# GpSimd makes the low half of every sixth expert weight tile

## What was changed

Tiles whose number c in the turn (3 to 26; the number runs three ahead of the position in the order) leaves 5 when divided by 6 get their low half from GpSimd: c = 5, 11, 17 and 23, which are gate 5, up 3, gate 1 of the next expert and down 4. The other twenty stay with VectorE. GpSimd counts its tiles in a semaphore of its own, and whoever needs a tile (TensorE for the product, SyncE for reusing the slot) waits on the semaphore of the engine that makes it.

```diff
+        PER_POOL = 6
+
+        def of_pool(c):
+
+            return c % PER_POOL == PER_POOL - 1
+
+        def n_pool(c):
+
+            return c // PER_POOL
+
+        def after_lo(eng, b, c):
+
+            if of_pool(c):
+                eng.wait_ge(lo_pool, b * (NCH // PER_POOL) + RAW + n_pool(c + 1))
+            else:
+                eng.wait_ge(lo, b * (NCH - NCH // PER_POOL) + RAW + c + 1 - n_pool(c + 1))
...
-                        sp.wait_ge(lo, b * NCH + place(i) + (2 if first_next else 1))
+                        after_lo(sp, b, place(i + (1 if first_next else 0)) - RAW)
...
-                    pe.wait_ge(lo, b * NCH + RAW + c + 1)
+                    after_lo(pe, b, c)
...
+            @block.gpsimd
+            def _(pool):
+                bound = pool.value_load(table[0:1, NBLK + 1:NBLK + 2], min_val=NE, max_val=NBLK)
+
+                def split_lo(b, c):
+                    pool.wait_ge(hi, b * NCH + c + 1)
+                    pool.tensor_tensor(wl[:, c % RING], raw[:, c % RAW], f(wh[:, c % RING]), ALU.subtract
+                                       ).then_inc(lo_pool, 1)
...
+                def body(b):
+                    for i in range(NCH):
+                        if of_pool(place(i)):
+                            split_lo(b, place(i))
+
+                turns(pool, body, bound)
+
             @block.vector
             def _(dve):
                 dve.nop().then_inc(lo, RAW)
+                dve.nop().then_inc(lo_pool, RAW)
...
                 def split_lo(b, c):
+                    if of_pool(c):
+                        return
                     dve.wait_ge(hi, b * NCH + c + 1)
                     dve.tensor_tensor(wl[:, c % RING], raw[:, c % RAW], f(wh[:, c % RING]), ALU.subtract
                                       ).then_inc(lo, 1)
```

More of the change, by code:

```diff
@@ L1177, in phase_experts @@
         x_in, x_t, x_hi, x_lo = sem("x_in"), sem("x_transposed"), sem("x_hi"), sem("x_lo")
-        hi, lo, used = sem("w_hi"), sem("w_lo"), sem("chunk_used")
+        hi, lo, used, lo_pool = sem("w_hi"), sem("w_lo"), sem("chunk_used"), sem("w_lo_of_pool")
         sg_ok, h_ok, h_t, h_hi, h_lo = sem("silu_ready"), sem("h_ready"), sem("h_transposed"), sem("h_hi"), sem("h_lo")
```

## The program it belongs to

```python
def expert_block(args):
    xblk, e = args
    h = jax.nn.silu(xblk @ w_gate[e]) * (xblk @ w_up[e])
    return h @ w_down[e]

yb = lax.map(expert_block, (xb, block_e)).reshape(P, D)
```

## Baseline

| what | value |
|---|---|
| time, median of 3 runs | 2240.03 us (2237.47 to 2240.47) |
| span of the profiled execution | 2235.9 us |
| TensorE matmul busy, whole span | 1928.3 us (86%) |
| VectorE busy | 1558.6 us (70%), of it low halves of expert tiles 895.7 us (774 of 1219 ns) |
| ScalarE busy | 1223.2 us (55%), of it high halves of expert tiles 751.4 us (774 of 1052 ns) |
| GpSimd busy | 172.1 us (8%) |
| in the experts, 1000 to 1100 us: TensorE, VectorE, ScalarE, GpSimd busy | 96.94, 86.75, 80.77, 0.00 us |
| there: granted clock, DMA share | 1.00, 0.98 at 376 GB/s |
| from the first matmul of one tile to that of the next without a wait | 1.36 us (1004.67 to 1006.03) |
| raw tiles, issue to landing, 900 to 1250 us | 5.8 to 7.4 us (medians) |

### Its profile

One profiled execution on the slowest core, in us unless ns is written; L12 is line 12 of the kernel. 1 busy time (PEld: TensorE's weight loads), 2 busy tenths in 40 slices (PEclk: granted clock), 3 DMA queues, 4 the chain that ended last, 5 costly groups with the idle time before them and its releaser, 6 DMA issues. The chain is left out here.

```text
span 2235.9 us, 29673 instructions
## 1 busy us (share of the span) xinstructions
PE 1928.3 (86%) x8577; PEld 1528.8 (68%) x8577; DVE 1558.6 (70%) x1845; ACT 1223.2 (55%) x1486; POOL 172.1 (8%) x215
## 2 busy tenths in 40 slices
PE   6699999999697499999999991788399999999992
PEld 1578687777586377777777770567277777777772
DVE  4775757485424488888888886224388888888885
ACT  4223121313311378787888883222288888878783
POOL 0013131232100100000000001000100000000002
PEclk9799999999797699999999995897599999999996
DMA  9365747465622699999999983130699999999994
GB/s 340 125 217 159 244 122 258 145 218 157 236 96 96 231 362 375 375 379 375 380 366 385 365 329 131 48 114 22 234 376 365 382 370 380 375 376 379 376 378 157
DMA packets 194658, 603.53 MB, mean 270 GB/s; under 512 B 21912, under 2 KB 33320, under 8 KB 193981
## 3 DMA queue, kind: packets, MB, share of 16 engines
q1 hardware_dynamic: 170474, 519.66, 62.3%
q10 hardware_dynamic: 13540, 46.16, 5.2%
q0 software_dynamic: 10608, 37.28, 5.1%
HBM read 550.03 MB, written 52.99 MB: 270 GB/s over the span
## 5 line engine op out<-in xcount | busy, mean ns | idle before, releaser
L1362 DVE TENSOR_TENSOR moe_wl<-raw,moe_wh 128x1024 fp32r<-128x1024 f32 x774 | 895.7, 1219 | 151.8 <-ACT moe_wh L1302 147.0
L1302 ACT ACTIVATE moe_wh<-raw 128x1024 fp32r<-128x1024 f32 x774 | 751.4, 1052 | 21.0 <-PE moe_pg L324 20.6
L322 PE MATMUL moe_pg<-moe_wh,moe_xh 128*128 128x512 f32 x524 | 213.7, 408 | 31.9 <-DVE moe_wl L1362 31.9
L322 PE MATMUL moe_pd<-moe_wh,moe_hh 128*128 128x512 f32 x512 | 208.1, 407 | 4.5 <-DVE moe_wl L1362 0.9
L322 PE MATMUL heads_pj<-heads_wh,hTh 128*128 128x512 f32 (+1 forms) x512 | 198.1, 387 | 14.5 <-DVE heads_rt L730 9.2
L323 PE MATMUL moe_pg<-moe_wl,moe_xh 128*128 128x512 f32 x524 | 206.3, 394 | 0.0
L324 PE MATMUL moe_pg<-moe_wh,moe_xl 128*128 128x512 f32 x524 | 206.2, 394 | 0.0
L322 PE MATMUL moe_pu<-moe_wh,moe_xh 128*128 128x512 f32 x512 | 202.5, 395 | 0.0
L324 PE MATMUL moe_pd<-moe_wh,moe_hl 128*128 128x512 f32 x512 | 200.3, 391 | 0.0
L323 PE MATMUL moe_pd<-moe_wl,moe_hh 128*128 128x512 f32 x512 | 200.0, 391 | 0.0
L324 PE MATMUL moe_pu<-moe_wh,moe_xl 128*128 128x512 f32 x512 | 199.6, 390 | 0.0
(11 more groups left out here) (264 smaller groups left out, 2967.8 us busy)
## 6 DMA issues: line engine op xcount, KB each, us to landing
raw<-in_moe_w_gate_dram SPq DMA_DIRECT2D x262, 512.0 KB, 6.2
raw<-in_moe_w_up_dram SPq DMA_DIRECT2D x256, 512.0 KB, 5.8
raw<-in_moe_w_down_dram SPq DMA_DIRECT2D x256, 512.0 KB, 7.4
head_raw<-in_w_mod_dram SPq DMA_DIRECT2D x80, 512.0 KB, 4.5
moe_xb<-xs_scr ACTq DMA_DIRECT2D x36, 512.0 KB, 6.8
ys_scr<-moe_yb ACTq DMA_DIRECT2D x34, 512.0 KB, 7.5
head_raw<-in_ret_w_in_dram SPq DMA_DIRECT2D x32, 512.0 KB, 5.1
xs_scr<-heads_zero POOLq DMA_DIRECT2D x25, 512.0 KB, 7.2
```

The lines of the kernel that those rows point to most:

```text
L322: pe.matmul(out, lhs[0], rhs[0], start=start, stop=False)
L1302: act.activation(wh[:, c % RING], raw[:, c % RAW], ACT.Copy).then_inc(hi, 1)
L1362: dve.tensor_tensor(wl[:, c % RING], raw[:, c % RAW], f(wh[:, c % RING]), ALU.subtract).then_inc(lo, 1)
```

## Timing with the edit

The kernel now needs 1.8% more time.

The changed kernel took 2280.95 us (median of 4 runs, 2277.26 to 2283.61) against 2238.93 us of the kernel before (4 runs, 2237.47 to 2240.47): 42.0 us more, a ratio of 1.0182 with a 95% interval of 1.0167 to 1.0197. The span of the profiled execution is 2275.2 us against 2235.9.

The account below looks back on a forecast made before the run. It took a loop between TensorE and ScalarE as the bound, with VectorE off the path. Added GpSimd latency of 0.2 to 1.2 us per turn, taken as 1.1 over 32 turns, gave 35 us: 2275 us, range 2243 to 2320.

Parts of the forecast that it names:

- The bound: Two expert phases: a loop between TensorE and ScalarE sets the end, not VectorE, which waits 45.0 us for ScalarE's high halves.
- relief for VectorE: Expert loop: the 4.9 us per turn taken from VectorE (4 tiles of 1.22 us) are off the path.
- the failed step: Second gate tile of the next expert: GpSimd's low half just arrives in time, so no wait was counted there.
- The two late tiles: Third gate and fifth down tile: GpSimd delivers after TensorE wants them, new waits of 0.4 to 0.9 and 0 to 0.5 us.
- GpSimd's tile at 2.4 to 2.9 us: Four tiles per turn: 1024 columns on GpSimd take some 2.4 to 2.9 us, against 1.2.
- a new wait of 0.4 to 0.9 us at gate 5: Third gate tile: wanted at 1025.3, delivered at 1025.7 to 1026.2; about 0.2 us absorbed two tiles on.
- 0 to 0.5 us at down 4: Fifth down tile: high half ready at about 1012.9, wanted by TensorE at 1015.5, a wait of 0 to 0.5 us.
- The size: Whole expert loop: 0.2 to 1.2 us per turn times 32, 6 to 38 us; 1.1 us or 35 us taken.
- The upper part of the latencies: Sum per turn: 1.1 us taken from 0.2 to 1.2, because both engines read the same tiles at once.

## Review

### Why the prediction was right, and what it missed

The main cause of the slowdown is that two low halves come later from GpSimd than they came from VectorE, in the one loop that sets the time. With GpSimd making only the third gate tile of the turn (gate 5) and the fifth down tile (down 4), the kernel took 2272.21 us against 2237.90, and a turn 37.32 us against 36.26: 1.06 of the 1.30 us per turn that the full change costs.

**The bound.** The prediction said that the time is set by a loop between TensorE and ScalarE, with VectorE off it, so that relief for VectorE brings nothing. That held for the amount of VectorE's work, though not for the moment at which a single tile of it is done, as the failed step below shows. VectorE went on waiting for ScalarE (50.6 us from 900 to 1250 us, 45.0 us before), and TensorE's old wait at the turn's first gate tile stayed (1.31 us before, 1.34 after). With GpSimd making only the fourth up tile (up 3), one VectorE tile less per turn and no new wait, the kernel took 2240.07 us, a ratio of 0.9999 (0.9987 to 1.0011).

**The two late tiles.** It put GpSimd's tile at 2.4 to 2.9 us, against 1.2 us on VectorE; they took 2.7 to 3.2. It expected a new wait of 0.4 to 0.9 us at gate 5, of which 0.2 would be absorbed by the wait two tiles on; measured 0.80 us, and with this tile alone 0.59 us per turn (2254.79 us). The wait two tiles on is indeed gone. It expected 0 to 0.5 us at down 4 (its own times, reckoned as at gate 5, give 0 to 0.4); measured 0.55 us of wait, and with this tile alone 0.46 us per turn (2253.98 us). Both together cost the sum of both. The delay at gate 5 came back in full (0.80 less 0.19 for the wait that went away), that at down 4 to more than four fifths, as forecast: there is hardly any slack in the loop behind them.

What the prediction did not see is where that time comes from. In each of the 128 tiles of the changed kernel a VectorE tile was in progress when GpSimd's started, and GpSimd's tile ended 2.25 to 2.28 us after the end of that VectorE tile. With 0.42 us left, at gate 5, it took 2.68 us; with 0.61 us left, at down 4, 2.88 us. So the recorded times contain a wait for VectorE. How long a tile of 1024 columns takes undisturbed no run shows. Of GpSimd's 512-column instructions in the kernel before, one group took 1.28 to 1.29 us each. The other took 1.26 to 1.74 us; one of 1.74 us ended 1.15 us after the VectorE instruction in progress, so 0.13 us of its own time ran within the wait. With the same 0.13 us, an undisturbed tile of 1024 columns would take about 2.4 us (an estimate). Of the 0.80 us at gate 5 about 0.3 would then be the wait behind VectorE, and of the 0.55 us at down 4 nearly all. So the size that the prediction took fitted in part by luck: the mean of 1520 ns from which it had its upper end already held such waits.

**The step that failed.** The prediction counted the second gate tile of the next expert (gate 1) as free, because GpSimd's tile arrives just in time, and took VectorE as relieved by 4.9 us per turn. In the changed kernel GpSimd's tile does arrive in time there (0.08 us before TensorE starts on it). But VectorE's next tile, which started 0.9 us after GpSimd's, lasted 2.88 us instead of 1.22, the product h, which VectorE makes next, came late, and TensorE waited 0.34 and 0.18 us ahead of the transposes of h. That goes with a cost of 0.24 us per turn in the full change (37.56 us against 37.32 with VectorE making gate 1 and up 3 again), about 8 of the 42 us. The relief never existed as busy time: VectorE's low halves took 919.9 us in 646 tiles against 895.7 us in 774. With GpSimd making only gate 1, a turn cost 0.81 us more (2264.62 us), since there its tile was 0.58 us late on top: 1.0 us of a VectorE tile were left when it started, and it took 3.27 us. That the two engines hold each other up, whatever the data, was shown by a GpSimd subtraction of the same shape on three tiles of its own, which no one reads and no engine waits for: 2301.4 us (one run), 1.96 us more per turn, and four VectorE tiles in 6.83 us instead of 4.63.

The Trainium skill has this on the page "SBUF — State Buffer", section "SBUF: two separate sides": VectorE instructions with two SBUF inputs and GpSimd instructions that read SBUF take a shared pair of ports in turn, whole instructions at a time. By that rule the held tile ends one tile's time after GpSimd; the trace agrees (1.08 us after, where a tile alone takes 1.22). In the other direction it agrees as well: whether 0.42 or 1.0 us of the VectorE tile were left, GpSimd's tile ended 2.25 to 2.28 us after it, so its recorded time grows by the whole of what was left.

**The size.** The prediction took 1.1 us per turn, 35 us, 2275 us; measured were 1.30 us per turn and 42.0 us, 2280.95 us, inside its range of 2243 to 2320. Its 1.1 us are the two late tiles, which together measured 1.06; the sum has no term for h, and its top of 1.2 us per turn, 38 us, was passed. The range held the result because it was drawn wider than the sum. The upper part of the latencies was taken because both engines read the same tiles at once. That the engines disturb each other was right, but separate tiles conflict just as well, and the two delays were not reckoned: VectorE's tile behind GpSimd's, and GpSimd's behind VectorE's.

Added up from single tiles the loss would have been 1.86 us per turn (0.59 + 0.81 + 0.46 + 0). It is less because gate 1 costs less beside gate 5. Gate 5's delay makes ScalarE wait 0.55 us before it copies the transposes of x, and VectorE catches up in that time; so 0.43 us instead of 1.0 us of its tile are left when GpSimd starts on gate 1, and that tile takes 2.70 instead of 3.27 us and is in time.

### What to carry to other kernels

Work taken from an engine that was itself waiting brought nothing here; before work moves to a slower engine, look in the timeline at how long after the input's arrival the consumer wants each tile. Here 2.7 to 2.9 us against 1.2 cost time at two positions of the turn. At a third (up 3) even 3.05 us were free, as TensorE came to the tile 0.24 us after it was ready. And an elementwise GpSimd instruction beside VectorE instructions that read two SBUF tensors didn't run in parallel with them here: count its duration as a hold of VectorE and what is left of VectorE's instruction as a delay of GpSimd's, and keep it away from the VectorE instruction that others wait for.

### What the runs showed of the hardware

- The hold goes by engine and not by tile. One GpSimd subtraction of 128 x 1024 per turn on private tiles made the VectorE tile behind it last 3.42 to 3.43 us instead of 1.22. ScalarE's high halves, made at the same time in the same buffers, kept their time in the changed kernel (1050 ns against 1052).
- The hold works in both directions. GpSimd's 128 x 1024 subtraction ended 2.24 to 2.28 us after the VectorE tile that was in progress at its start, in all 128 of the changed kernel and in all of the other runs, with 0.41 to 1.05 us of that tile left; the VectorE tile behind it ended 1.08 to 1.09 us after GpSimd. GpSimd's recorded times of 2.66 to 3.31 us differ by that wait alone, so "busy" of both engines contains time in which they only waited for each other.
- A wait of TensorE for a weight tile costs more than its length: matmuls start 0.23 us apart in a run, but the second one after such a wait starts 0.34 us after the first (1031.70 and 1032.04 us in the kernel after).
